# Cross attention in plain fp32 with unsplit inputs, and the first expert query's weights rounded earlier

## The chip, the cores and the metric

The kernel runs on one core of one Trainium2 chip. The metric is device time in microseconds (us) of one execution: the median over several executions, and beside it one profiled execution whose trace all rows below come from. The engines are TensorE (PE, with its weight loads as PEld), VectorE (DVE), ScalarE (ACT), GpSimd (POOL) and the queue of SyncE (SP), which issues most DMAs.

## The reference, cut to what matters

Two layers. Each runs three mixing branches, a projection `w_o` into the residual `x`, a cross attention on a memory of 256 rows, and a layer that fetches experts by index. Only the middle of a layer is touched by the change:

```python
x = x + merged @ w_o[i]
x = x + memory_cross_attention(rmsnorm(x, norm_xattn[i]), rmsnorm(mem, norm_mem[i]), xa_wq[i], xa_wkv[i], xa_wo[i])
x = x + peer_ffn(rmsnorm(x, norm_ffn[i]), peer_wq[i], peer_k1[i], peer_k2[i], peer_u[i], peer_v[i])

def memory_cross_attention(h, mem, wq, wkv, wo):      # 4 heads of 64
    q = (h @ wq).reshape(b, l, XA_HEADS, XA_HEAD_DIM)
    ...
    p = jax.nn.softmax(s, axis=-1).astype(h.dtype)
    o = jnp.einsum('bhlm,bmhd->blhd', p, v).reshape(b, l, XA_WIDTH)
    return o @ wo
```

The sequence has 256 tokens (two tiles `tt` of 128) and the model is 1024 wide (8 tiles `kt` of 128). All arithmetic is in fp32.

## The kernel before

**Weights in units.** The dense weights of a layer are 88 units of 128x1024 fp32 (512 KB), streamed by SP through `ring`, which has four slots: unit n lies in slot n % 4. A unit in `WHOLE` is multiplied as it lies, in fp32, one matmul for each tile of it, against inputs that are fp32 too. Every other unit is split: ScalarE rounds it to `w_hi` (`weights_hi`, L904, type fp32r), GpSimd subtracts to get the remainder `w_lo` (`weights_lo`, L372), the input is split the same way into a high and a low part, and `product` issues three matmuls (L405 to L407: high by high, high by low, low by high) in the place of one (L404). Before the change units 4 to 31 are whole, and from unit 32 on all are split: among them 76 to 83 (`w_o`, `U_WO`), 84 and 85 (`xa_wq`, `U_XQ`), and 86 and 87 (`xa_wo`, `U_XO`).

**The place of the change** is the chain between the mixing branches and the experts, once in each layer. Each engine executes its own instructions in the order of the code, and semaphores tie them together. In order of time:

- `w_o`: four jobs (two token tiles by two column halves) of split matmuls; `add_all(J_WO)` on VectorE adds each to `x` (L1671), then takes the sum of squares of a token tile (`row_squares`, L1141).
- The norm: ScalarE takes the root (L832), VectorE scales the rows (L1160), TensorE transposes them into PSUM banks (L417, 16 transposes).
- The query: for each half of `kt` and each token tile ScalarE writes the high part `h_hi` with the gain (`norm_hi`, L862, four instructions), and then VectorE the low part `h_lo` (`norm_T`, L1187, four instructions). `columns_T(J_XQ, ...)` multiplies; it waits for `h_lo` of both token tiles of a half. ScalarE copies the result out (`evac(J_XQ)`, L912).
- Scores (L786), softmax on VectorE (L1689 to L1697) and ScalarE (L1046), transposes of the probabilities (L793), copied by ScalarE (L1053), the product with the values (L804).
- The output: VectorE splits the result into `b_hi` and `b_lo` (`cut_in_two`, L1171 and L1173), once for each token tile; TensorE multiplies by `xa_wo` in four jobs through two PSUM banks, so the third job waits until VectorE has added the first to `x`. `add_all(J_XO)` adds and squares as above.
- The experts: norm, transposes, query (`peer_query`), keys (L551), routing on VectorE, and then eight heads of 32 gathers each (L353), whose rows VectorE multiplies (L1346) and TensorE mixes (L562).

**The weights of the expert query.** `wq` (1 MB for a head, in the buffer `zs`) is split too: ScalarE rounds it into slots 0 and 1 of `w_hi` (`peer_hi`, L1061), VectorE subtracts into `w_lo` (`query_rest`, L1329). Those slots also serve the ring. For head 0 `peer_hi` stands after cross attention's last ScalarE copy (L1053), and `query_rest` between the splits of the cross attention's output and `add_all(J_XO)`. The norm with the gain and the copy out of PSUM that the change uses in their place is written as at a layer's start, where `hT32` is made in fp32, token tile 0 by ScalarE and token tile 1 by VectorE (L1399), for `columns_T(J_U, ...)` with whole units.

## Time and profile before

| | |
|---|---|
| median of 3 executions | 2167.6 us (2166.54 to 2169.5) |
| the profiled execution's own time | 2167.82 us |
| its span, first to last instruction | 2165.8 us |
| mean granted TensorE clock | 0.939 of full speed |
| busy: PE, DVE, ACT, POOL | 83%, 70%, 45%, 42% |
| DMA queue of the gathers (software) | 536.90 MB of 655.94 MB |

A row of a timeline gives the start, the time from the first start to the last end of the instructions merged in it, the engine, the line and operation, what is written and read, how many there are (x), and in brackets how long the engine was idle before and what ended that. A wait on the chain costs time; a wait off it costs none.

### The profile page before, as it was taken

To read this page: it belongs to the slowest core of one execution; us is meant where nothing else is said; L and a number is where in the kernel's file an instruction comes from. 1 tells how busy PE (TensorE), PEld (TensorE's weight loads), DVE (VectorE), ACT (ScalarE), POOL (GpSimd) and SP (SyncE) were. 2 spreads that over 40 slices of the span, in tenths; PEclk is the share of its full clock that TensorE was granted. 3 is DMA by queue.
4 is the path that set the end of the run, shared out by engine and by line. 5 is a ranking of instruction groups with operands and counts; after the bars stand their busy time and mean duration, and the time that the engine had idled before them with its cause. 6 is when DMAs were issued, how large, how long until landed. Compare 5 with 4: busy or idle time off the path is not lost.

```text
span 2165.8 us, 26213 instructions
## 1 busy us (share of the span) xinstructions
PE 1801.4 (83%) x7458; PEld 1092.1 (50%) x7458; DVE 1523.7 (70%) x3138; ACT 975.0 (45%) x2357; POOL 909.1 (42%) x646
## 2 busy tenths in 40 slices
PE   7999987398788788787989999874887788788886
PEld 6859986344344344232568698863343343343322
DVE  6893484777877877867668835746777777778765
ACT  4447444244444444444445464342454444444443
POOL 1017673144444444444400276732444444444462
PEclk9999998699999999999999999996999999999999
DMA  5344442399999999999923344514999999999996
GB/s 199 117 146 136 147 169 94 129 421 420 421 422 422 422 422 422 422 421 421 389 84 111 123 156 131 181 59 180 421 421 422 421 422 422 422 421 422 421 421 288
DMA packets 103428, 655.94 MB, mean 303 GB/s; under 512 B 11440, under 2 KB 11440, under 8 KB 35504
## 3 DMA queue, kind: packets, MB, share of 16 engines
q0 software_dynamic: 73728, 536.90, 59.6%
q1 hardware_dynamic: 29616, 117.98, 16.2%
q8 instruction: 44, 0.72, 0.1%
q14 instruction: 40, 0.33, 0.0%
HBM read 652.74 MB, written 2.10 MB: 302 GB/s over the span
## 4 chain that ended last, share of the span: by engine, by line
PE 36%; DVE 24%; DMA 21%; issue 5%; ACT 5%; DVEq 4%; POOL 3%; ACTq 1%; POOLq 0%; SPq 0%
DMA arena<-in_table,idx 21%; PE psum L562 15%; PE psum L405 5%; DVE psum L1346 5%; PE psum L406 5%; PE psum L407 5%; PE psum L404 3%; POOL arena L353 2%; DVE arena L1537 1%; PE psum L417 1%; DVE xn L1141 1%; ACT gates L1088 1%; DVE arena L1504 1%; DVE b_hi L1171 1%; DVE arena L1642 1%
## 5 line engine op out<-in xcount | busy, mean ns | idle before, releaser
L562 PE MATMUL psum<-arena,gates 128*128 128x512 f32 x2048 | 999.0, 634 | 269.6 <-ACT gates L1088 269.2
L353 POOL DMA_INDIRECT arena<-in_table,idx x512 | 606.8, 1185 | 807.9 <-PE psum L562 598.1
L1346 DVE CUSTOM_DVE_ANT_0 psum<-arena,xn 128x1024 f32<-128x1024 f32 x512 | 631.5, 1233 | 290.4 <-DMA arena<-in_table,idx 258.7
L562 PEld LDWEIGHTS psum<-arena,gates 128*128 128x128 f32 x2048 | 386.1, 199 | 849.7 <-ACT gates L1088 485.4
L372 POOL TENSOR_TENSOR w_lo<-ring,w_hi 128x1024 fp32r<-128x1024 f32 x112 | 291.4, 2619 | 354.3 <-ACT w_hi L904 353.8
L1083 ACT ACTIVATE small<-small 128x1 f32<-128x1 f32 x512 | 102.6, 200 | 547.4 <-DVE small L1346 546.4
L405 PE MATMUL psum<-h_hi,w_hi 128*128 128x256 f32 x800 | 240.4, 301 | 4.0 <-DVE h_lo L1187 2.5
L406 PE MATMUL psum<-h_lo,w_hi 128*128 128x256 f32 x800 | 227.0, 284 | 0.0
L407 PE MATMUL psum<-h_hi,w_lo 128*128 128x256 f32 x800 | 226.7, 283 | 0.0
L1088 ACT ACTIVATE gates<-const,small 128x128 f32<-128x128 f32 x512 | 205.6, 402 | 36.9 <-PE psum L562 1.3
L904 ACT ACTIVATE w_hi<-ring 128x1024 fp32r<-128x1024 f32 x112 | 118.1, 1066 | 119.1 <-PE psum L407 102.0
L1085 ACT ACTIVATE small<-small 128x1 f32<-128x1 f32 x512 | 150.7, 294 | 36.1 <-issue 0.8
L405 PEld LDWEIGHTS psum<-h_hi,w_hi 128*128 128x128 f32 x800 | 154.0, 193 | 13.5 <-issue 10.2
L406 PEld LDWEIGHTS psum<-h_lo,w_hi 128*128 128x128 f32 x800 | 154.1, 193 | 7.2 <-issue 7.2
L407 PEld LDWEIGHTS psum<-h_hi,w_lo 128*128 128x128 f32 x800 | 154.0, 193 | 0.0
L404 PE MATMUL psum<-zs,ring 128*128 128x256 f32 x608 | 136.3, 384 | 0.4 <-DVE zs L1399 0.4
L404 PEld LDWEIGHTS psum<-zs,ring 128*128 128x128 f32 x608 | 115.8, 192 | 19.6 <-issue 4.1
L1346 DVE DVE_READ_ACCUMULATOR2_ANT small<- 128x1 f32 x512 | 72.1, 141 | 0.0
L417 PE MATMUL psum<-const,xn 128*128 128x128 f32 x144 | 30.6, 394 | 43.4 <-DVE xn L1160 33.6
L1618 DVE TENSOR_TENSOR xn<-arena,psum 128x512 f32<-128x512 f32 x8 | 5.1, 684 | 85.5 <-PE psum L736 85.5
L404 PE MATMUL psum<-ring,zs 128*128 128x512 f32 (+1 forms) x192 | 63.5, 488 | 0.0
L912 ACT ACTIVATE arena<-psum 128x512 f32<-128x512 f32 x28 | 16.7, 603 | 102.0 <-PE psum L404 76.5
(304 smaller groups left out, 2138.3 us busy)
## 6 DMA issues: line engine op xcount, KB each, us to landing
ring<-in_units SPq DMA_DIRECT2D x176, 512.0 KB, 3.5
zs<-in_wq SPq DMA_DIRECT2D x16, 1024.0 KB, 8.9
arena<-in_table,idx POOLq DMA_INDIRECT x512, 12.6
par<-in_par SPq DMA_DIRECT2D x2, 799.0 KB, 6.4
arena<-in_mem SPq DMA_DIRECT2D x1, 1024.0 KB, 6.6
x<-in_x SPq DMA_DIRECT2D x1, 1024.0 KB, 8.7
memT_scratch<-arena SPq DMA_DIRECT2D x1, 1024.0 KB, 4.1
uT<-in_g_ffn SPq DMA_DIRECT2D x2, 512.0 KB, 5.3
```

What stands on the lines that cost most here:

```text
L353: pool.indirect_dma_start(out=rows[:, k % SLOTS, :], out_offset=None, in_=table_d, in_offset=bass.IndirectOffsetOnAxis(ap=idx[:, tt, k:k + ...
L372: nc.gpsimd.tensor_tensor(w_lo[:, n % RING, :], ring[:, n % RING, :], w_hi[:, n % RING, :].bitcast(F32), ALU.subtract).then_inc(lo_ready.s ...
L404: return nc.tensor.matmul(out, a[0], b[0], start=start, stop=stop)
L405: nc.tensor.matmul(out, a[0], b[0], start=start, stop=False)
L406: nc.tensor.matmul(out, a[0], b[1], start=False, stop=False)
L407: return nc.tensor.matmul(out, a[1], b[0], start=False, stop=stop)
L562: m = nc.tensor.matmul(M[2 * tt + half][:, :], diag[:, k % 4, :], rows[:, k % SLOTS, D + half * HALF:D + (half + 1) * HALF], start=(first ...
L904: A(w_hi[:, n % RING, :], ring[:, n % RING, :], ACT.Copy).then_inc(hi_ready.sem, 1)
L1083: A(act_gelu[:, k:k + 1], act_dot[:, k:k + 1], ACT.Gelu_apprx_tanh)
L1085: A(act_w[:, k:k + 1], act_gelu[:, k:k + 1], ACT.Copy, scale=gcur[:, tt, k:k + 1])
L1088: A(diag[:, k % 4, :], ident, ACT.Copy, scale=act_w[:, k:k + 1]).then_inc(diag_ready.sem, 1)
L1346: V.tensor_tensor_reduce(out=junk, in0=rows[:, s, 0:D], in1=xn[:, tt, :], scale=1.0, scalar=0.0, op0=ALU.mult, op1=ALU.add, accum_out=act_ ...
```

## The change

- Units 84 to 87 join `WHOLE`: `xa_wq` and `xa_wo` are multiplied in fp32 as they lie, and the splits of these four units on ScalarE and GpSimd are gone. Their ring slots come free when TensorE has used them, and no longer when GpSimd has.
- The query's input is `hx32`, in fp32: token tile 0 written by ScalarE, token tile 1 by VectorE, each straight from the transposes. The output's input is `ox32`, one copy for each token tile in the place of a split.
- `peer_hi(0)` stands before the norm of cross attention, behind a wait for 82 used units of the layer (`U_WO + 6`).
- `query_rest(L, 0)` stands before the copies of the cross attention's output.
- The semaphores' counts for each layer follow (`hi_made` 10 for 14, `hT_ready` 8 for 12).

```diff
-WHOLE = range(U_UQKVX, U_GAB)
+WHOLE = [*range(U_UQKVX, U_GAB), *range(U_XQ, UNITS)]
...
+        hx32, ox32 = cut(arena, 5120, KT, SEQ), cut(arena, 7168, 2, SEQ)
...
-                weights_lo(WHOLE[-1] + 1, UNITS)
+                weights_lo(U_GAB, U_XQ)
...
+                        elif src is xT:
+                            pe.wait_ge(hx_tile0.sem, at(hx_tile0, kt // 4 + 1))
+                            pe.wait_ge(hx_tile1.sem, at(hx_tile1, kt // 4 + 1))
...
-                columns_T(J_XQ, U_XQ, hT, ready=4)
+                columns_T(J_XQ, U_XQ, xT, ready=0)
...
-                    rows_N(lambda tt: job(J_XO + 2 * c + tt), U_XO + c, 1, 2, HALF, bT,
+                    rows_N(lambda tt: job(J_XO + 2 * c + tt), U_XO + c, 1, 2, HALF, (ox32,),
...
-                weights_hi(U_XQ + 3)
+                weights_hi(U_XQ)
+                act.wait_ge(unit_used.sem, unit_used.at(L, U_WO + 6))
+                peer_hi(0)
                 norm_root(ms_ready.at(L, 3), 1)
-                norm_hi(lambda k: xT_full.at(L, 8 + k), pr("g_x"))
+                for half in range(2):
+                    act.wait_ge(xT_full.sem, xT_full.at(L, 8 + 2 * half + 1))
+                    for k in range(4):
+                        kt = 4 * half + k
+                        i = A(hx32[:, kt, 0:P], M[half][:, k * P:(k + 1) * P], ACT.Copy, scale=pr("g_x")[:, kt:kt + 1])
+                    i.then_inc(hx_tile0.sem, 1)
...
-                act.wait_ge(unit_used.sem, unit_used.at(L, U_XO))
-                peer_hi(0)
...
-                norm_T(lambda k: hi_made.at(L, 6 + k), pr("g_x"))
+                for half in range(2):
+                    dve.wait_ge(xT_full.sem, xT_full.at(L, 8 + 2 * half + 2))
+                    for k in range(4):
+                        kt = 4 * half + k
+                        i = TS(hx32[:, kt, P:2 * P], M[2 + half][:, k * P:(k + 1) * P], pr("g_x")[:, kt:kt + 1], None,
+                               ALU.mult)
+                    i.then_inc(hx_tile1.sem, 1)
...
+                query_rest(L, 0)
                 for tt in range(TT):
                     dve.wait_ge(ox_full.sem, ox_full.at(L, tt + 1))
                     ts = slice(tt * P, (tt + 1) * P)
-                    cut_in_two(b_hi[:, 0:2, ts], b_lo[:, 0:2, ts],
-                               M[2 + tt][:, 0:2 * P].rearrange("p (j t) -> p j t", j=2)).then_inc(ox_ready.sem, 1)
-                query_rest(L, 0)
+                    V.tensor_copy(ox32[:, :, ts], M[2 + tt][:, 0:2 * P].rearrange("p (j t) -> p j t", j=2)).then_inc(
+                        ox_ready.sem, 1)
                 add_all(J_XO)
```

ScalarE from the end of the `w_o` weights to the expert query's norm, before (line 904 is `weights_hi`, 862 the high part, 912 the copy out of the query, 1061 `peer_hi`):

```order
L904 ACTIVATE w_hi<-ring 128x1024 x17
L832 ACT_TABLE_LOAD
L832 ACTIVATE small<-small 128x2
L862 ACTIVATE h_hi<-psum,par 128x128 x16
L904 ACTIVATE w_hi<-ring 128x1024
L912 ACTIVATE arena<-psum 128x512
...
L1053 ACTIVATE arena<-psum 128x512 x4
L1061 ACTIVATE w_hi<-zs 128x2048
L832 ACT_TABLE_LOAD
```

And with the change (911, 1058, 919, 1072 and 928 are the same places in the new numbering):

```order
L911 ACTIVATE w_hi<-ring 128x1024 x14
L928 ACTIVATE w_hi<-zs 128x2048
L839 ACT_TABLE_LOAD
L839 ACTIVATE small<-small 128x2
L1058 ACTIVATE arena<-psum,par 128x128 x8
L919 ACTIVATE arena<-psum 128x512
...
L1072 ACTIVATE arena<-psum 128x512 x4
L839 ACT_TABLE_LOAD
```

Three roundings of units leave the run ahead of the root and one stands no longer behind the norm; the rounding of `wq` moves from behind the last copies to before the table load of the root; 16 small copies become 8.

VectorE from the second softmax scaling to the first addition of the cross attention's output, before (1697 is the scaling, 1171 and 1173 the split, 1329 `query_rest`, 1671 the addition):

```order
L1697 TENSOR_TENSOR arena<-arena,small 128x1024
L1171 CAST b_hi<-psum 128x2x128
L1173 TENSOR_TENSOR b_lo<-psum,b_hi 128x2x128
L1171 CAST b_hi<-psum 128x2x128
L1173 TENSOR_TENSOR b_lo<-psum,b_hi 128x2x128
L1329 TENSOR_TENSOR w_lo<-zs,w_hi 128x2048
L1671 TENSOR_TENSOR x<-x,psum 128x512
```

And with the change:

```order
L1715 TENSOR_TENSOR arena<-arena,small 128x1024
L1341 TENSOR_TENSOR w_lo<-zs,w_hi 128x2048
L1721 COPY arena<-psum 128x2x128 x2
L1683 TENSOR_TENSOR x<-x,psum 128x512
```

The subtraction of `wq` now stands ahead of what waits for TensorE, and two copies stand where two splits stood.

TensorE over the same stretch with the change, from the transposes of the norm to those of the next norm (419 the transposes, 406 the single fp32 product, 793 scores, 800 transposes of probabilities, 811 values):

```order
L419 MATMUL psum<-const,xn 128x128 x16
L406 MATMUL psum<-arena,ring 128x256 x16
L793 MATMUL psum<-kvx,arena 128x256 x8
L800 MATMUL psum<-const,arena 128x128 x16
L811 MATMUL psum<-arena,kvx 64x128 x16
L406 MATMUL psum<-ring,arena 128x512 x8
L419 MATMUL psum<-const,xn 128x128 x16
```

The 16 products of 256 columns stood before as 48 (16 each at lines 405, 406 and 407), and the 8 of 512 columns as 24; nothing else moved on TensorE.

## Rows read from the trace of the kernel before

**Rows 1.** The page's chain that ended last, by engine.

```profile
PE 36%; DVE 24%; DMA 21%; issue 5%; ACT 5%; DVEq 4%; POOL 3%; ACTq 1%; POOLq 0%; SPq 0%
```

**Rows 2.** Timeline of ScalarE: query copies of heads 1 and 7, each layer.

```profile
444.73 0.60 ACT L1065 ACTIVATE gates<-psum 128x512 f32<-128x512 f32 x1 [7.42 <-PE psum L407]
...
934.99 0.60 ACT L1065 ACTIVATE gates<-psum 128x512 f32<-128x512 f32 x1 [3.79 <-PE psum L407]
...
1519.31 0.60 ACT L1065 ACTIVATE gates<-psum 128x512 f32<-128x512 f32 x1 [7.36 <-PE psum L407]
...
2009.04 0.60 ACT L1065 ACTIVATE gates<-psum 128x512 f32<-128x512 f32 x1 [5.14 <-PE psum L407]
```

**Rows 3.** Timeline of VectorE after the output projection, layer 0.

```profile
348.10 0.69 DVE L1671 TENSOR_TENSOR x<-x,psum 128x512 f32<-128x512 f32 x1 [8.83 <-PE psum L407]
348.92 2.48 DVE L1141 CUSTOM_DVE_ANT_0 xn<-x 128x1024 f32<-128x1024 f32 x1
...
351.33 0.68 DVE L1671 TENSOR_TENSOR x<-x,psum 128x512 f32<-128x512 f32 x1
352.14 1.23 DVE L1141 CUSTOM_DVE_ANT_0 xn<-x 128x1024 f32<-128x1024 f32 x1
```

**Rows 4.** Timeline of GpSimd, the same stretch.

```profile
347.94 2.38 POOL L372 TENSOR_TENSOR w_lo<-ring,w_hi 128x1024 fp32r<-128x1024 f32 x1 [0.32 <-ACT w_hi L904]
```

**Rows 5.** Timeline of ScalarE from the output projection to the expert norm.

```profile
344.08 1.06 ACT L904 ACTIVATE w_hi<-ring 128x1024 fp32r<-128x1024 f32 x1 [1.66 <-PE psum L407]
...
356.09 4.24 ACT L862 ACTIVATE h_hi<-psum,par 128x128 fp32r<-128x128 f32 x16 [2.24 <-PE psum L417]
...
366.16 0.60 ACT L912 ACTIVATE arena<-psum 128x512 f32<-128x512 f32 x1 [4.88 <-PE psum L407]
...
377.76 1.90 ACT L1061 ACTIVATE w_hi<-zs 128x2048 fp32r<-128x2048 f32 x1
```

**Rows 6.** Timeline of TensorE: transposes, query, output; the expert norm of layer 1.

```profile
354.94 3.68 PE L417 MATMUL psum<-const,xn 128*128 128x128 f32 x16 [5.51 <-DVE xn L1160]
359.57 0.36 PE L405 MATMUL psum<-h_hi,w_hi 128*128 128x256 f32 x1 [0.96 <-DVE h_lo L1187]
...
361.55 0.39 PE L405 MATMUL psum<-h_hi,w_hi 128*128 128x256 f32 x1 [0.31 <-DVE h_lo L1187]
...
365.85 0.28 PE L407 MATMUL psum<-h_hi,w_lo 128*128 128x256 f32 x1
...
380.25 0.47 PE L405 MATMUL psum<-w_hi,b_hi 128*128 128x512 f32 x1 [0.16 <-issue]
...
382.84 0.39 PE L407 MATMUL psum<-w_hi,b_lo 128*128 128x512 f32 x1
...
1464.95 4.02 PE L417 MATMUL psum<-const,xn 128*128 128x128 f32 x16 [4.77 <-DVE xn L1162]
```

**Rows 7.** Timeline of TensorE at the start of layer 1.

```profile
1095.81 3.63 PE L417 MATMUL psum<-const,xn 128*128 128x128 f32 x16 [4.24 <-DVE xn L1160]
1099.27 7.07 PE L404 MATMUL psum<-zs,ring 128*128 128x256 f32 x32
```

**Rows 8.** Half-microsecond windows of TensorE: busy, granted clock, DMA share, GB/s.

```profile
358.50:359.00 0.50, 0.11 (x1) 0.93 0.00 0
...
1471.00:1471.50 0.50, 0.50 (x5) 0.69 0.00 0
```

**Rows 9.** Timeline of VectorE around the cross attention's output, layers 0 and 1.

```profile
379.22 0.42 DVE L1171 CAST b_hi<-psum 128x256 fp32r<-128x256 f32 x1 [4.02 <-PE psum L804]
...
380.96 2.28 DVE L1329 TENSOR_TENSOR w_lo<-zs,w_hi 128x2048 fp32r<-128x2048 f32 x1
...
385.63 0.69 DVE L1671 TENSOR_TENSOR x<-x,psum 128x512 f32<-128x512 f32 x1 [1.19 <-PE psum L407]
...
388.41 1.23 DVE L1141 CUSTOM_DVE_ANT_0 xn<-x 128x1024 f32<-128x1024 f32 x1
...
1452.44 0.42 DVE L1171 CAST b_hi<-psum 128x256 fp32r<-128x256 f32 x1 [2.79 <-PE psum L804]
```

More of the change, by code:

```diff
@@ L78 @@
 ROW = 2 * D
-WHOLE = range(U_UQKVX, U_GAB)
+WHOLE = [*range(U_UQKVX, U_GAB), *range(U_XQ, UNITS)]
 SPLIT = UNITS - len(WHOLE)
 def split_no(n):
-    return n if n < WHOLE[0] else n - len(WHOLE)
+    return n if n < U_UQKVX else n - (U_GAB - U_UQKVX)
 class Signal:
@@ L235, in build @@
         xn_ready = sig("xn_ready", 8, 2)
-        xT_full, hi_made, hT_ready = sig("xT_full", 16, 4), sig("hi_made", 14, 2), sig("hT_ready", 12, 2)
+        xT_full, hi_made, hT_ready = sig("xT_full", 16, 4), sig("hi_made", 10, 2), sig("hT_ready", 8, 2)
         hT32_late = sig("hT32_late", 2)
+        hx_tile0, hx_tile1 = sig("hx_tile0", 2), sig("hx_tile1", 2)
         tile_done = sig("tile_done", 7)
@@ L445, in _ @@
             ALLP = slice(None)
+            xT = (hx32,)
             def tile_T(out, w, i, kts, src, k0=0, ready=None):
@@ L537, in peer_query @@
                     if first and half == 0 and kt % 4 == 0:
-                        pe.wait_ge(hT_ready.sem, hT_ready.at(L, 10 + kt // 2))
+                        pe.wait_ge(hT_ready.sem, hT_ready.at(L, 6 + kt // 2))
                     q = slice(kt * SEQ + half * P, kt * SEQ + (half + 1) * P)
@@ L898, in weights_hi @@
                 def weights_hi(upto):
-                    for n in range(max(made[0], WHOLE[-1] + 1), min(upto, UNITS)):
+                    for n in range(max(made[0], U_GAB), min(upto, U_XQ)):
                         act.wait_ge(unit_in[n % RING].sem, unit_in[n % RING].at(L, 16 * (n // RING + 1)))
@@ L916, in _, with peer_hi @@
                 norm_hi(lambda k: xT_full.at(L, k), pr("g_mix"), hT32, (0,))
+                def peer_hi(h):
+                    act.wait_ge(wq_in.sem, wq_in.at(L, h * 16 + 16))
+                    A(w_hi[:, 0:2, :], wq, ACT.Copy).then_inc(wq_hi.sem, 1)
                 def turns(c):
@@ L1054, in _ @@
                           M[(4, 0)[tt] + kb][:, :], ACT.Copy).then_inc(pTx_ready.sem, 1)
-                assert made[0] == UNITS
-                def peer_hi(h):
-                    act.wait_ge(wq_in.sem, wq_in.at(L, h * 16 + 16))
-                    A(w_hi[:, 0:2, :], wq, ACT.Copy).then_inc(wq_hi.sem, 1)
+                assert made[0] == U_XQ
                 def query_out(h):
@@ L1709, in _ @@
                 norm_rows(x, root_ready.at(L, 4), gain=gnat)
-                norm_T(lambda k: hi_made.at(L, 10 + k), None)
+                norm_T(lambda k: hi_made.at(L, 6 + k), None)
                 dve.wait_ge(sk_ready.sem, sk_ready.at(L, 1))
```

## Prediction

> **What bounds the kernel now.** I read the chain that ended last first [rows 1]: TensorE 36%, VectorE 24%, DMA 21%. No engine bounds the kernel alone, so each stage has to be read by itself. The experts take most of the span, and there the gathers set the pace. From the query copy of head 1 to that of head 7 layer 0 takes 934.99 - 444.73 = 490.3 us and layer 1 takes 2009.04 - 1519.31 = 489.7 us [rows 2]: the expert stage has a length of its own, whatever lies ahead of it. Work saved ahead of it moves it as a whole and should be kept. The change lies ahead of it, once in each layer, in a stretch that is one serial chain: TensorE stood idle 5.51 us ahead of the transposes, from 349.43 on, for VectorE; ScalarE's copy of the query waited 4.88 us for TensorE; VectorE waited 4.02 us for the product with the values [rows 5, 6, 9]. So here a shorter step of any engine on the chain counts fully. Three steps of it change.
>
> **1. The sum of squares beside GpSimd (removed contention).** The sum of squares takes 1.23 us where it runs alone and 2.48 us at 348.92 [rows 3]. In that moment GpSimd makes the low part of unit 86, from 347.94 to 350.32 [rows 4]. Such an instruction alone would have ended at 350.15, and TensorE had finished its last `w_o` product by 349.43 [rows 6], so the next addition, at 351.33 [rows 3], waited for VectorE alone. With units 84 to 87 whole GpSimd's last subtraction is that of unit 83, three before this one at 2.72 us apart, and it is over before 343. VectorE then takes 1.23 us: 2.48 - 1.23 = 1.25 us saved per layer.
>
> **2. The query.** Before, ScalarE's copy out of it starts at 366.16, 11.2 us after the first transpose at 354.94 [rows 5, 6]. ScalarE made 16 high parts in 4.24 us, VectorE the low parts behind them, and TensorE waited for these twice, 0.96 and 0.31 us; from 361.55 to 365.85 it then issued 36 products at 0.12 us, of 48 in all. The new form stands in the trace, at the start of layer 1, with the same 16 transposes and the same division of the copies over the two engines: the first fp32 product starts 1099.27 - 1095.81 = 3.46 us after the first transpose, and 32 products take 7.07 us without a break, 0.22 us each [rows 7]. So one fp32 product replaces three at 0.12 us: 16 x 0.22 = 3.5 us, and with 0.2 us until ScalarE sees it the copy starts 3.46 + 3.5 + 0.2 = 7.2 us after the first transpose, 4.0 us earlier than now.
>
> That holds where the clock has risen by then. The transposes take 0.23 us each in both places, at a granted clock of 0.5, which is 1.2 GHz. In layer 0's cross attention the clock rose to 2.4 GHz in the window from 358.50, 3.6 us after the first transpose; in layer 1's expert norm, whose transposes start at 1464.95, in the window from 1471.00, more than 6 us after [rows 6, 8]. Now the products start 1.1 us earlier after the transposes than at 359.57, so a late rise is paid for, at half of each microsecond that it is late. I take 0.5 us for it, near the early rises, since those are in the nearest places: 4.0 - 0.5 = 3.5 us per layer. The bounds: 4.0 us, and with all 16 products at 1.2 GHz, 16 x 0.43 = 6.9 in the place of 3.5, 0.6 us.
>
> The Trainium skill says in "FP8 and Floating Point Precision", section TensorE Precision Notes, that true fp32 takes four passes through the array. By that an fp32 product would cost four of the 0.12 us and the query would save nothing; by the row of this form, 0.22 us, it costs about two, and I go by the row.
>
> **3. From the values to the second sum of squares.** Before: first `b_hi` at 379.22, last sum of squares from 388.41 to 389.64, 10.4 us [rows 9]. In it lie the split (high and low, TensorE starts 1.03 us after 379.22), the output's jobs of 6 products at 0.235 us (380.25 to 382.84 is eleven steps) [rows 6], and `query_rest`, 2.28 us from 380.96, which holds up the first addition and with it, through the PSUM bank, the third job. After, with t = 0 at the copy:
> - the copy takes 0.42 us as the cast does; TensorE starts at about 0.5;
> - no row has an fp32 product of 512 columns here that I would rest on; by twice the 0.22 us it is 0.44, so a job of two takes 0.9 us: jobs one and two end at 1.4 and 2.3;
> - VectorE adds the first from 1.65 to 2.3, so job three starts at 2.4 and ends at 3.3, with 0.2 us to VectorE, 3.5; the second addition is done by then;
> - from the third addition to the end nothing changes: 389.64 - 385.63 = 4.0 us [rows 9]. The fourth job, ready by 4.4, is covered by the sum of squares ahead of its addition.
>
> End at 7.5: 10.4 - 7.5 = 2.9 us saved per layer. If the product is as dear as at 1.2 GHz (0.87 us each) the three jobs take 2.6 us more, and 0.3 us is left: the lower bound. The upper is 2.9 plus 0.2.
>
> **What is costed at nothing.** `query_rest` (2.28 us) now lies in the idle time ahead of the copies: 4.02 us in layer 0, 2.79 us in layer 1 [rows 9]; it fits, in layer 1 by 0.5 us. Without that cover at most 2.28 us come back, 1.5 if those transposes run at full clock. `peer_hi(0)`, 1.90 us, waits for unit 81, which released ScalarE at 344.08 [rows 5]; it ends near 346.0, behind it stands a table load, and the root is not wanted before VectorE's second sum of squares ends at 353.37 [rows 3]. Uncovered it would cost 1.9. Behind it on ScalarE stands only that root. SP: the slots of units 84 to 87 come free at their use, some up to 20 us later than now, for units of the next layer's memory keys, wanted at that layer's end, some 600 us on; the second head's `wq` is asked for some 5 us earlier, in a stretch with idle DMA. Four subtractions and four roundings of units less per layer are off the chain but for step 1. Head 0's transposes and query stay as they are.
>
> **The sum.** 1.25 + 3.5 + 2.9 = 7.65 us per layer, 15.3 us for two. The profiled execution took 2167.8 us (span 2165.8), 0.2 us from the median 2167.6: 2167.8 - 15.3 = **2152.5 us**, 0.7% faster. A measurement of this kernel tells about 0.2% (4.3 us) from no change.
>
> **The rivals.**
> - *The clock stays low through the query* in both layers: TensorE no longer pauses between transposes and products, so they come before the rise. For it: the rise at over 6 us in layer 1's expert norm [rows 8]. Against it: 3.6 us in this very place, and 3.4 us at layer 1's start [rows 7]. Then step 2 gives 0.6 us: 1.25 + 0.6 + 2.9 = 4.75, twice is 9.5: 2158.3 us. Chance 0.18.
> - *The sum of squares stays long*, because its 2.48 us have another reason than GpSimd, such as the DMAs landing then. Against it: no DMA slows the others of its kind so. Step 1 is gone: 2155.0 us. Chance 0.08.
> - *Four passes*, as by the page above: 0.48 us for 256 columns, 0.96 for 512. Step 2 then gives 11.2 - (3.46 + 7.7 + 0.2) = -0.2, step 3 with three jobs of 1.9 gives -0.1, and the layer is left with 1.0: 2165.8 us, no change. The row of 0.22 us is of the same operands' types and shape. Chance 0.03.
> - *Slower, by the same mechanism with the low clock*: with m the time of a 256-column fp32 product the layer's saving is about 14.5 - 28 m (16 of them in the query, 12 in three jobs of the output); it is positive at 0.22 and at 0.43 and changes sign at m = 0.52. Only four passes at 1.2 GHz, 0.96 us, reach it: 12.4 us lost per layer, 2192.6 us. Nothing in the trace shows such a product; the chance of 0.03 stands for this and for a first head that falls into step worse than now, of which [rows 2] show no sign.
> - *As forecast*: 0.62. The rest, 0.06, is the cover of `query_rest` lost or partly so (2.28 us per layer back, 2157.1 us).
>
> **Numbers.** The range reaches from 2149.5 us (step 2 at 4.0, step 3 at 3.1, and 0.7 us from earlier rises in the later transposes, 9.1 per layer) to 2158.5 us (the low clock). Faster by over 0.2%: 0.93; within 0.2%: 0.04; slower: 0.03. Low-clock cases stay on the faster side.
>
> **What the profile after would show.** The first sum of squares behind `w_o` at 1.23 us, with no work of GpSimd later than the subtraction of unit 83. Sixteen fp32 products behind the transposes with hardly a pause, and ScalarE's copy 7.2 to 8.2 us after the first transpose (10.5: the clock stayed low). `query_rest` inside VectorE's wait for the values, and 7.5 us from the first copy to the end of the second sum of squares. ScalarE's rounding of `wq` at about 344, and the root no later than now relative to its cause. Heads 1 to 7 again 490 us apart. I would be wrong if the fp32 product takes more than 0.3 us at full clock, if VectorE's copy comes late behind `query_rest`, or if the expert stage gives the time back.

## The result and the profile after

| | before | with the change |
|---|---|---|
| median, same chip | 2168.24 us (2164.87 to 2172.65, 6 runs) | 2158.74 us (2158.29 to 2159.37, 6 runs) |
| ratio, 95% interval | | 0.996 (0.9949 to 0.997) |
| profiled execution: time, span | 2167.82, 2165.8 us | 2159.33, 2157.5 us |
| mean granted clock | 0.939 | 0.940 |

The change makes the kernel 0.4% faster, by 9.5 us between these medians. The forecast was 15.1 us from median to median, 2152.5 us, with a range up to 2158.5: too much was expected. The profiled executions differ by 8.3 us in span, and all views below are of them.

VectorE after the output projection in layer 0, with the change (start, duration, line, what is written and read), answers to [rows 3]:

```profile
348.12 0.69 DVE L1683 TENSOR_TENSOR x<-x,psum 128x512 f32<-128x512 f32 x1 [8.83 <-PE psum L409]
348.94 1.23 DVE L1153 CUSTOM_DVE_ANT_0 xn<-x 128x1024 f32<-128x1024 f32 x1
...
350.90 1.23 DVE L1153 CUSTOM_DVE_ANT_0 xn<-x 128x1024 f32<-128x1024 f32 x1
```

The sum of squares takes 1.23 us where it took 2.48, and the stretch starts at the same time as before. GpSimd's last subtraction before it, where [rows 4] had one at 347.94:

```profile
339.80 2.40 POOL L374 TENSOR_TENSOR w_lo<-ring,w_hi 128x1024 fp32r<-128x1024 f32 x1 [0.31 <-ACT w_hi L911]
```

TensorE in layer 0 (L419 transposes, L406 the plain fp32 product, L800 transposes of the probabilities, L811 values); it answers to [rows 6]:

```profile
353.70 3.68 PE L419 MATMUL psum<-const,xn 128*128 128x128 f32 x16 [4.26 <-DVE xn L1172]
357.17 7.76 PE L406 MATMUL psum<-arena,ring 128*128 128x256 f32 x32
365.62 2.00 PE L793 MATMUL psum<-kvx,arena 64*128 64x256 f32 x16 [0.69 <-ACT arena L919]
371.96 1.77 PE L800 MATMUL psum<-const,arena 128*128 128x128 f32 x8 [4.34 <-DVE arena L1715]
374.06 1.83 PE L800 MATMUL psum<-const,arena 128*128 128x128 f32 x8 [0.34 <-DVE arena L1715]
375.83 2.02 PE L811 MATMUL psum<-arena,kvx 128*64 128x128 f32 x32
377.78 7.13 PE L406 MATMUL psum<-ring,arena 128*128 128x512 f32 x16
```

Here is what the forecast missed. The query has 16 plain products, as the order of instructions ahead of the prediction says (`x16`), and the trace has **32 records** of them; the output has 8 products and 16 records. The transposes have one record each. So a plain fp32 product leaves two records of 0.22 us: 7.76 / 16 = 0.48 us in layer 0, where the clock rose during them, and 7.14 / 16 = 0.45 us at full clock (a row of experiment 8 below). The scores and values, also plain fp32, show the same: 8 and 16 issued, 16 and 32 records. The `x32` in [rows 7] were 16 products as well.

ScalarE, same layer: the early rounding of `wq`, the copy out of the query; then the query copies of head 0 in layer 0 and of the heads that answer to [rows 2]:

```profile
344.04 1.92 ACT L928 ACTIVATE w_hi<-zs 128x2048 fp32r<-128x2048 f32 x1 [4.32 <-PE psum L409]
...
352.42 0.20 ACT L839 ACTIVATE small<-small 128x2 f32<-128x2 f32 x1 [5.16 <-DVE small L1158]
...
364.97 0.60 ACT L919 ACTIVATE arena<-psum 128x512 f32<-128x512 f32 x1 [7.26 <-PE psum L406]
...
399.17 0.60 ACT L1079 ACTIVATE gates<-psum 128x512 f32<-128x512 f32 x1 [5.44 <-PE psum L409]
...
441.66 0.60 ACT L1079 ACTIVATE gates<-psum 128x512 f32<-128x512 f32 x1 [7.05 <-PE psum L409]
...
933.36 0.60 ACT L1079 ACTIVATE gates<-psum 128x512 f32<-128x512 f32 x1 [4.87 <-PE psum L409]
...
1510.01 0.60 ACT L1079 ACTIVATE gates<-psum 128x512 f32<-128x512 f32 x1 [6.83 <-PE psum L409]
...
1999.38 0.60 ACT L1079 ACTIVATE gates<-psum 128x512 f32<-128x512 f32 x1 [3.79 <-PE psum L409]
```

The query's copy starts 364.97 - 353.70 = 11.3 us after the first transpose: before 11.2, forecast 7.2 to 8.2. Heads 1 to 7 are 491.7 and 489.4 us apart (before 490.3 and 489.7), so the expert stage kept its length within 1.4 us.

VectorE around the cross attention's output, answering to [rows 9]:

```profile
373.93 2.28 DVE L1341 TENSOR_TENSOR w_lo<-zs,w_hi 128x2048 fp32r<-128x2048 f32 x1
377.01 0.42 DVE L1721 COPY arena<-psum 128x256 f32<-128x256 f32 x1 [0.80 <-PE psum L811]
...
379.80 0.69 DVE L1683 TENSOR_TENSOR x<-x,psum 128x512 f32<-128x512 f32 x1 [1.49 <-PE psum L406]
381.51 0.69 DVE L1683 TENSOR_TENSOR x<-x,psum 128x512 f32<-128x512 f32 x1 [1.03 <-PE psum L406]
383.23 0.69 DVE L1683 TENSOR_TENSOR x<-x,psum 128x512 f32<-128x512 f32 x1 [1.03 <-PE psum L406]
...
386.02 1.23 DVE L1153 CUSTOM_DVE_ANT_0 xn<-x 128x1024 f32<-128x1024 f32 x1
```

`query_rest` lies in the gap and leaves 0.80 us of it. But VectorE now waits 1.03 us for each job of two fp32 products. From the first copy to the end of the last sum of squares it takes 387.25 - 377.01 = 10.2 us; before 10.4, forecast 7.5.

Two windows of TensorE with the clock's rise in the query, layers 0 and 1 (window, its length, busy, granted clock, DMA share, GB/s), answering to [rows 8]:

```profile
358.50:359.00 0.50, 0.50 (x4) 0.94 0.00 0
...
1426.50:1427.00 0.50, 0.50 (x2) 0.56 0.00 0
```

The first window is nearly all at full clock and the second nearly all at half. So the clock rose from 1.2 to 2.4 GHz 4.9 us after the first transpose in layer 0, and 3.9 us after the one in layer 1 (at 1423.01). Before, it rose 3.6 and 4.4 us after.

**Where the 8.3 us are.** I cut the spans at the first sum of squares behind `w_o` and at head 0's query copy, in each layer. Before and after: ahead of the stretch 348.92 and 348.94 us; layer 0's stretch 52.92 and 50.23; between the stretches 1021.53 and 1019.07; layer 1's stretch 52.54 and 49.50; behind it 689.9 and 689.8. So 5.7 us were gained in the changed stretches and 2.5 between them, where nothing was changed.

Some 1.6 of these 2.5 us come at the start of layer 1's `w_o`, where the lead of the kernel with the change grows from 3.6 to 5.1 us over the same instructions. TensorE there, before:

```profile
1399.60:1406.60 7.00, 6.34 (x15) 0.51 0.22 72
```

and with the change, 3.6 us earlier:

```profile
1396.00:1403.00 7.00, 6.30 (x22) 0.76 0.24 76
```

The granted clock is 0.51 in the one and 0.76 in the other, and 7 x 0.25 = 1.75 us: the clock accounts for that part. The other 0.9 us was not traced.

The 5.7 us, by row starts (layer 0 and layer 1): sum of squares 1.25 and 1.25; first transpose to query copy -0.05 and 0.52; query copy to first output copy 1.02 and -0.03; the output 0.18 and 0.17; last sum of squares to head 0's query copy 0.28 and 1.13. So steps 2 and 3 together gave 0.8 us in both layers, and step 1 gave 2.5. The other 2.4 us lie in two parts in which TensorE's work is the same in both kernels, and there the clock differs. TensorE from 372 to 379 us, before:

```profile
372.00:379.00 7.00, 5.71 (x34) 0.52 0.00 0
```

and with the change:

```profile
372.00:379.00 7.00, 6.66 (x51) 0.76 0.00 0
```

At layer 1's expert norm, where the 1.13 us lie, it is 0.51 before (1464.50 to 1471.50) and 0.76 with the change (1457.50 to 1464.50).

### The profile page after: what moved, and what is told of

It is laid out like the page before. It is cut to its first block, busy times and chain, and to the rows that moved or that the text cites. A ratio compares the mean times of both kernels' runs of the same rounds, so it can differ in the third digit from the quotient of the medians.

```text
span 2157.5 us, 26057 instructions
## 1 busy us (share of the span) xinstructions
PE 1806.5 (84%) x7410; PEld 1087.1 (50%) x7410; DVE 1517.6 (70%) x3118; ACT 963.5 (45%) x2333; POOL 889.2 (41%) x638
## 4 chain that ended last, share of the span: by engine, by line
PE 37%; DVE 23%; DMA 20%; ACT 5%; issue 5%; DVEq 4%; POOL 3%; ACTq 2%; POOLq 0%; SPq 0%
DMA arena<-in_table,idx 19%; PE psum L569 15%; DVE psum L1358 5%; PE psum L407 5%; PE psum L408 4%; PE psum L409 4%; PE psum L406 4%; POOL arena L355 2%; ACTq L1089 1%; DVE arena L1549 1%; ACT L1097 1%; PE psum L419 1%; DVE xn L1153 1%; ACT gates L1102 1%; ACT small L1099 1%
## 5 line engine op out<-in xcount | busy, mean ns | idle before, releaser
L374 POOL TENSOR_TENSOR w_lo<-ring,w_hi 128x1024 fp32r<-128x1024 f32 x104 | 271.6, 2631 | 329.0 <-ACT w_hi L911 328.5
L407 PE MATMUL psum<-h_hi,w_hi 128*128 128x256 f32 x768 | 230.2, 300 | 1.4 <-POOL w_lo L374 1.2
L408 PE MATMUL psum<-h_lo,w_hi 128*128 128x256 f32 x768 | 217.3, 283 | 0.0
L409 PE MATMUL psum<-h_hi,w_lo 128*128 128x256 f32 x768 | 217.2, 283 | 0.0
L911 ACT ACTIVATE w_hi<-ring 128x1024 fp32r<-128x1024 f32 x104 | 109.3, 1063 | 107.7 <-PE psum L409 88.5
L407 PEld LDWEIGHTS psum<-h_hi,w_hi 128*128 128x128 f32 x768 | 147.2, 192 | 9.7 <-issue 7.8
L408 PEld LDWEIGHTS psum<-h_lo,w_hi 128*128 128x128 f32 x768 | 147.3, 192 | 7.2 <-issue 7.2
L409 PEld LDWEIGHTS psum<-h_hi,w_lo 128*128 128x128 f32 x768 | 147.2, 192 | 0.0
L406 PE MATMUL psum<-zs,ring 128*128 128x256 f32 x608 | 136.2, 384 | 0.4 <-DVE zs L1411 0.4
L406 PEld LDWEIGHTS psum<-zs,ring 128*128 128x128 f32 x608 | 115.5, 192 | 19.7 <-issue 4.1
L406 PE MATMUL psum<-ring,zs 128*128 128x512 f32 (+1 forms) x192 | 63.5, 488 | 0.0
L419 PE MATMUL psum<-const,xn 128*128 128x128 f32 x144 | 29.5, 380 | 40.2 <-DVE xn L1172 31.1
```

The costliest lines, as they stand in the source:

```text
L374: nc.gpsimd.tensor_tensor(w_lo[:, n % RING, :], ring[:, n % RING, :], w_hi[:, n % RING, :].bitcast(F32), ALU.subtract).then_inc(lo_ready.s ...
L406: return nc.tensor.matmul(out, a[0], b[0], start=start, stop=stop)
L407: nc.tensor.matmul(out, a[0], b[0], start=start, stop=False)
L408: nc.tensor.matmul(out, a[0], b[1], start=False, stop=False)
L409: return nc.tensor.matmul(out, a[1], b[0], start=False, stop=stop)
L911: A(w_hi[:, n % RING, :], ring[:, n % RING, :], ACT.Copy).then_inc(hi_ready.sem, 1)
```

## The experiments

Theory A: a plain fp32 product of 256 columns takes 0.44 us, so it is no shorter than the three split ones (3 x 0.12 = 0.36), and steps 2 and 3 give nearly nothing at equal clock. Theory B: the product takes 0.22 us as forecast, and something else hides the gain.

L0 and L1 name the stretch of layer 0 and of layer 1 as cut above.

**1. The query's products twice.** Each is added a second time, so the query is doubled.

```diff
+                    if src is xT:
+                        product(out, both(w, ALLP, slice(q, q + P)), both(src, ALLP, k0 + kt, ALLP), kt == 0, False)
...
-                                 kt == 0, kt == kts - 1)
+                                 kt == 0 and src is not xT, kt == kts - 1)
```

> The changed kernel with each of the 16 fp32 products of the cross attention's query issued twice into the same accumulation; the query comes out doubled, the rest is as it was. Theory A (a single fp32 product is two records of the trace, 0.22 us each for 256 columns, so 0.44 us a product): 64 records in each layer, 7.0 us more per layer between the first transpose and ScalarE's copy (18.2 us in the place of 11.2 and 10.7), 14 us more in all, 2172 to 2174 us. Theory B (a product costs 0.22 us and the missing gain went to the low clock): 3.5 us more per layer, 7 us in all, about 2166 us, with windows at the low clock inside the products.

Measured: 2174.35 us (2172.44 to 2180.17, 5 runs), ratio to before 1.0033 (1.0018 to 1.0049). TensorE, layer 0:

```profile
355.31 3.68 PE L419 MATMUL psum<-const,xn 128*128 128x128 f32 x16 [4.27 <-DVE xn L1174]
358.77 15.05 PE L406 MATMUL psum<-arena,ring 128*128 128x256 f32 x64
```

32 products issued, 64 records, and 7.3 us more than with 16 (the copy starts 18.55 us after the first transpose instead of 11.27; in layer 1 17.7 instead of 10.7). Each added product costs 0.44 to 0.46 us, and the time is 0.4 us above the 2172 to 2174 us of theory A. Theory A stands and B falls.

**2. GpSimd out of the way, all else as before the change.**

```diff
-                weights_hi(U_XQ + 3)
+                weights_hi(U_XQ + 2)
```

> The kernel before with one number changed: unit 86 is rounded behind the cross attention's norm, with unit 87, and so GpSimd subtracts nothing while VectorE takes the sum of squares behind w_o. If GpSimd's work beside it made the 2.48 us: 1.23 us, 1.25 us per layer less, about 2.5 us faster than before (2165.7), if no clock change elsewhere adds to it. If DMAs or something else made it: 2.48 us stays and the time is that of before.

Measured: 2166.51 us (2163.98 to 2168.97, 11 runs), ratio 0.9991 (0.9982 to 1.0). VectorE, layer 0:

```profile
350.78 1.23 DVE L1141 CUSTOM_DVE_ANT_0 xn<-x 128x1024 f32<-128x1024 f32 x1
```

Holding back one rounding of ScalarE, and with it one subtraction of GpSimd, takes the 1.25 us away in both layers. The rounding itself had ended before the sum of squares began (346.80 + 1.06 us, against 348.92), so GpSimd's work beside it is the cause. Of the 2.5 us expected the medians show 1.0, and their interval, 0 to 3.9 us, holds both. L0 got no shorter, 53.26 us against 52.92: the clock there rose 8.8 us after the first transpose and not 3.6, and from the second sum of squares to the query's copy it took 15.28 us and not 14.02. In layer 1 it rose 4.0 us after, that part took 13.65, and L1 is 1.6 us shorter.

**3. The change without its two moves.** `peer_hi(0)` and `query_rest` stand where they stood before.

```diff
-                act.wait_ge(unit_used.sem, unit_used.at(L, U_WO + 6))
-                peer_hi(0)
...
+                peer_hi(0)
...
-                query_rest(L, 0)
                 for tt in range(TT):
                     dve.wait_ge(ox_full.sem, ox_full.at(L, tt + 1))
...
+                query_rest(L, 0)
                 add_all(J_XO)
```

> The changed kernel with the rounding and the subtraction of the first expert query's weights put back where they stood: fp32 cross attention alone. Theory A: an output job of two fp32 products takes 1.75 us, two jobs 3.5 us, so the subtraction of 2.28 us behind the second copy hides nearly wholly behind them; from the first copy to the end of the second sum of squares about 10.6 us against 10.2 with the moves, 0.4 us per layer lost, about 2159.6 us. Theory B (0.9 us a job): the subtraction stands on the path, 1.9 us per layer lost, about 2162.5 us.

Measured: 2161.14 us (2159.24 to 2166.67, 7 runs), ratio 0.9976 (0.9965 to 0.9988). VectorE, layer 0:

```profile
376.67 0.42 DVE L1719 COPY arena<-psum 128x256 f32<-128x256 f32 x1 [3.05 <-PE psum L811]
...
378.02 2.29 DVE L1340 TENSOR_TENSOR w_lo<-zs,w_hi 128x2048 fp32r<-128x2048 f32 x1
380.23 0.68 DVE L1682 TENSOR_TENSOR x<-x,psum 128x512 f32<-128x512 f32 x1
381.18 0.69 DVE L1682 TENSOR_TENSOR x<-x,psum 128x512 f32<-128x512 f32 x1 [0.26 <-PE psum L406]
```

The part takes 387.07 - 376.67 = 10.4 us with `query_rest` in it and 10.2 without. The subtraction is hidden here too: it runs while TensorE makes the first two jobs, of 1.7 us each. By these rows the move is worth 0.16 us a layer. The median is 2.4 us above the change's and lies between the two theories' times (2159.6 and 2162.5), with executions 7.4 us apart; the rows decide, and the rest of the 2.4 us is not traced. Part of it can be the clock: from the last sum of squares to head 0's query copy layer 1 takes 14.3 us here and 13.2 with the moves, over the same work.

**4. The output split again**, query plain, moves kept.

```diff
-WHOLE = [*range(U_UQKVX, U_GAB), *range(U_XQ, UNITS)]
+WHOLE = [*range(U_UQKVX, U_GAB), *range(U_XQ, U_XO)]
...
-                    rows_N(lambda tt: job(J_XO + 2 * c + tt), U_XO + c, 1, 2, HALF, (ox32,),
+                    rows_N(lambda tt: job(J_XO + 2 * c + tt), U_XO + c, 1, 2, HALF, bT,
```

> The changed kernel with the output weights (units 86 and 87) and their input split again, the query still fp32, the moves kept; these two units are rounded while TensorE multiplies the query. Theory A: three jobs of 1.41 us in the place of three of 1.75, less 0.5 us for the second half of the split, so from the first copy to the end of the second sum of squares 9.5 us in the place of 10.2: about 0.7 us per layer faster, 2157.3 us. Theory B: jobs of 1.41 us in the place of 0.9: 1.5 us per layer and the split's 0.5 slower, about 2162.5 us.

Measured: 2159.27 us (2156.63 to 2162.55, 6 runs), ratio 0.9965 (0.9953 to 0.9977). From the first split at 377.28 to the end of the second sum of squares it takes 9.4 us, and 9.4 in layer 1, against 10.2 with the plain products: jobs follow each other 1.36 us apart instead of 1.72. So by the rows making `xa_wo` whole costs 0.8 us a layer. The median shows no such gain: 2157.3 us was expected, and 2159.27 is 0.5 above the change's, with executions 5.9 us apart. The stretches are 0.6 us shorter and 0.5 us longer than the change's (49.64 and 50.00 us). The move of `query_rest` pays only beside the split output: 10.4 us there before, 9.4 now.

**5. All split, with the moves and without GpSimd's late subtraction.** Against experiment 4 the query differs, and one thing more: the rounding of `wq` (`peer_hi(0)`) stands behind the query's copy here and ahead of the norm there.

```diff
-                weights_hi(U_XQ + 3)
+                weights_hi(U_XQ + 2)
...
                 evac(J_XQ, qxT)
+                peer_hi(0)
...
+                query_rest(L, 0)
                 for tt in range(TT):
                     dve.wait_ge(ox_full.sem, ox_full.at(L, tt + 1))
```

> All four units split as before the change; unit 86 rounded after the query's copy; wq rounded ahead of the norm and query_rest ahead of the output's split. Against the kernel with only the output split (2159.3 us) it differs in the query alone. Theory A (a plain fp32 product of 256 columns takes 0.44 us, three split ones 0.36): the query's copy starts 11.2 to 11.3 us after the first transpose as with the plain product, and the total is within 2 us of 2159.3 plus up to 1 us a layer where the clock rises later, so 2159 to 2163. Theory B (the plain product takes 0.22 us): the query is 3.5 us a layer longer than with the plain product, total 2166. From the copy or split to the end of the second sum of squares both expect 9.4 us. I lean to 2161.

Measured: 2165.98 us (2164.09 to 2171.81, 12 runs), ratio 0.9996 (0.9987 to 1.0005). I leaned to 2161, and the time is the one written down for theory B: experiment 4, with the plain query, is 6.7 us faster in all, although its products are no shorter. L0 and L1 are 52.59 and 52.64 us here, 49.64 and 50.00 in experiment 4. TensorE in layer 0, the split query first (its transposes of the probabilities):

```profile
374.19 4.08 PE L793 MATMUL psum<-const,arena 128*128 128x128 f32 x16 [4.65 <-DVE arena L1696]
```

and the same place in experiment 4:

```profile
372.23 1.76 PE L801 MATMUL psum<-const,arena 128*128 128x128 f32 x8 [4.35 <-DVE arena L1716]
...
374.33 1.84 PE L801 MATMUL psum<-const,arena 128*128 128x128 f32 x8 [0.34 <-DVE arena L1716]
```

Of the 2.8 us a layer about 1.0 lies before the query's copy, 1.2 to 1.3 in the softmax, probabilities and values, and 0.5 in the expert query. Of the second part 0.3 us is the rounding of `wq`. ScalarE in layer 0 here:

```profile
367.39 1.90 ACT L1044 ACTIVATE w_hi<-zs 128x2048 fp32r<-128x2048 f32 x1
...
370.60 0.47 ACT L1052 ACTIVATE arena<-psum,small 128x256 f32<-128x256 f32 x1
```

The first exponential starts 3.71 us after the query's copy (at 366.89), and 3.40 us after it in experiment 4. For the rest of these two parts both kernels issue the same work, so theory A needed a second half: most of the difference comes through the granted clock. The clock's windows in layer 0 with the split query, and then in experiment 4:

```profile
358.00:360.00 2.00, 1.04 (x5) 0.50 0.00 0
360.00:362.00 2.00, 2.00 (x11) 0.50 0.03 8
362.00:364.00 2.00, 2.00 (x15) 0.73 0.00 0
```

```profile
358.00:360.00 2.00, 2.00 (x9) 0.79 0.03 8
360.00:362.00 2.00, 2.00 (x11) 1.00 0.00 0
```

With the split query the clock rises 8.6 us after the first transpose, in both layers; with the plain one 4.9 and 5.3 us after it. The split query leaves TensorE idle for 0.96 us behind the transposes and the plain one does not. That pause alone does not decide it. Before the change the clock rose 3.6 and 4.4 us after, with transposes that start 1.2 us later behind `w_o`; and experiment 2, with the same instructions as experiment 5 from the first sum of squares to the query's copy, has a rise 8.8 us after in layer 0 and 4.0 us after in layer 1. Over all traces up to here the split query saw a late rise (8.6 to 8.8 us) in three of six stretches, and the plain one in none of eight (3.9 to 5.6 us). So the split query is open to a late rise but does not always have it. What decides I leave open; the experiments below hold the clock up instead.

**6 and 7. The clock held up.** Into experiment 4's kernel, 32 transposes of a constant into an unused PSUM bank while TensorE would wait: once, ahead of the norm's transposes (6), or also ahead of those of the probabilities and of the expert norm (7).

```diff
+            def warm(n):
+                for _ in range(n):
+                    nc.tensor.transpose(M[5][:, 0:P], cst("later"), ident)
...
+                warm(32)
                 transposes(lambda k: xn_ready.at(L, 4 + k), xT_full)
```

> The kernel with only the output split, and 32 transposes of a constant into an unused PSUM bank in TensorE's idle time ahead of the cross attention norm's transposes. Theory A (at equal clock the change's gain in the query is nothing, and the granted clock is the lever): the 16 transposes then run at 0.12 us (1.8 instead of 3.7 us) and the query's copy starts about 9.3 us after the first of them instead of 11.3, 1.9 us a layer, 2155.5 us. Rival (the clock falls whatever TensorE does in that gap, or the 32 run over the end of it): no gain, or up to 3 us a layer lost if they all run at 1.2 GHz (32 x 0.23 = 7.4 us in a gap of 4.3): 2165.

> As the run before, and 32 such transposes also ahead of the transposes of the probabilities and ahead of those of the expert norm. Theory A: each place gives its 16 transposes 1.8 us back, and the expert query behind the third place runs at full clock throughout; about 5.5 us a layer, 2148 us. Rival: the clock falls anyway and each filler of 7.4 us at 1.2 GHz overruns a gap of 4.3: up to 9 us a layer lost, 2178.

Measured: one place 2160.28 us (2159.27 to 2162.83, 5 runs), ratio 0.9968 (0.9955 to 0.998); three places 2156.66 us (2153.70 to 2161.87, 6 runs), ratio 0.9949 (0.9935 to 0.9963). TensorE with three, layer 0:

```profile
354.04 3.65 PE L426 MATMUL psum<-const 128*128 128x128 f32 x32
...
358.46 2.19 PE L420 MATMUL psum<-const,xn 128*128 128x128 f32 x16 [0.77 <-DVE xn L1181]
...
375.27 1.09 PE L808 MATMUL psum<-const,arena 128*128 128x128 f32 x8 [0.70 <-DVE arena L1724]
```

The fillers fit into the waits, and the norm's 16 transposes take 2.19 us where they took 3.68. The query's part got 1.5 us shorter in both kernels (second sum of squares to copy, 14.08 to 12.61 us in layer 0). With one filler only, the next low stretch of the clock came at the probabilities and took 1.0 of it back (13.07 us for that part, 12.05 without any filler); with three it takes 11.30. L0 is 46.80 and L1 47.72 us, 5.1 us less than in experiment 4. Both expectations asked for more, 2155.5 and 2148 us. The stretches with one filler are 0.4 us shorter in all than in experiment 4 and the median is 1.0 us longer; with three only 2.6 of the 5.1 us show in the medians. Experiment 9 shows a fall of the clock far ahead of the stretch that both profiled executions had.

**8. The split query under fillers**: the kernel of experiment 5 with the same three fillers.

> All four units split (the kernel of the second call that had the query split and the moves), with the same three fillers of 32 transposes. It differs from the kernel with three fillers and the plain query (2156.7 us) in the query alone, and the granted clock should be at 2.4 GHz in both. Theory A2 (the plain query's gain of 2.8 us a layer over the split one came from the granted clock, as its products are no shorter): the query's copy starts 9.3 to 9.8 us after the first transpose, as with the plain product's 9.8, and the total is within 1.5 us of 2156.7, so 2155 to 2158. Rival (the plain query is better by itself, by its fewer instructions and waits): the gap of 6.7 us between the two without fillers stays, 2162 to 2164.

Measured: 2158.81 us (2156.92 to 2159.74, 5 runs), ratio 0.9956 (0.9943 to 0.997): 2.1 us above the plain query under the same fillers, where 6.7 lay between the two without, and outside both ranges written down. But that comparison flatters the split query: several executions with the plain one seem to have lost some 4 us far ahead of the stretch (experiment 9), and against the kernel of experiment 9 the gap is 6.4 us. So the medians do not show that equal clock closes the gap. In the profiled stretches it is 3.7 us of 5.6 (L0 49.04, L1 49.13). The copy starts 11.77 us after the first transpose, not 9.3 to 9.8 as expected. TensorE in layer 0:

```profile
354.67 2.19 PE L417 MATMUL psum<-const,xn 128*128 128x128 f32 x16 [0.77 <-DVE xn L1167]
358.84 0.35 PE L405 MATMUL psum<-h_hi,w_hi 128*128 128x256 f32 x1 [1.98 <-DVE h_lo L1194]
```

and its clock in a window behind that:

```profile
359.50:363.00 3.50, 3.50 (x19) 0.53 0.00 0
```

Full clock shortens the transposes, but not the 16 small instructions each of ScalarE and VectorE that make high and low parts. TensorE waits 1.98 us for them, and then the clock falls after all, in the query's own products. So the expectation missed because its condition, full clock in both, was not met: half of 3.5 us is 1.75 us, and 11.77 less these is 10.0, near the plain query's 9.8. With the 0.3 us of the `wq` rounding behind the copy these are the two differences in the rows up to the values; that a split query at full clock throughout would close the rest was not run. The plain query has half as many copies, divided over the two engines. Its first product waits 0.44 us and its clock stays at 1.00. TensorE in the kernel of experiment 9:

```profile
355.05 2.19 PE L420 MATMUL psum<-const,xn 128*128 128x128 f32 x16 [0.76 <-DVE xn L1182]
357.68 7.14 PE L407 MATMUL psum<-arena,ring 128*128 128x256 f32 x32 [0.44 <-DVE arena L1711]
```

**9. A fourth filler**, of 7 transposes, ahead of attention's scores.

```diff
+                warm(7)
                 for j in (J_Q, J_Q + 1, J_KV):
                     out_of(j)
```

> The kernel with three fillers and the plain query, and 7 more such transposes in a pause of 0.95 us ahead of attention's scores, near 73 us of the layer. In the profiled execution of the kernel with three fillers the granted clock fell to 0.5 there at 75.7 us and cost 4.3 us; in others it did not fall. Theory: the pause decides it, and with it filled the clock stays at 1.00 there in every execution: median 2153 us, and a scatter of executions narrower than the 8 us of the kernel with three. Rival (the fall has another cause or moves elsewhere): 2156.7 us and the same scatter.

Measured: 2152.42 us (2151.73 to 2154.18, 5 runs), ratio 0.993 (0.9917 to 0.9944), where 2153 was expected, the fastest kernel of the study, 6.3 us below the change. The executions lie within 2.5 us, where those with three fillers lay within 8.2. TensorE around the place with three fillers (a pause, and the clock behind it):

```profile
72.90:73.90 1.00, 0.05 (x2) 1.00 0.00 0
...
76.00:77.00 1.00, 1.00 (x4) 0.50 0.00 0
```

and with the fourth:

```profile
72.90:73.90 1.00, 0.78 (x7) 1.00 0.47 33
...
76.00:77.00 1.00, 1.00 (x7) 1.00 0.08 16
```

In the profiled execution with three fillers the stretch began 4.5 us later than in experiment 4, at 353.69 and not 349.18, from this fall on. Of the ten traces with this pause unfilled, two show the fall: this one and that of experiment 6. That the filler prevents it is therefore made likely by the median, 0.6 us from the one expected, and not shown by one trace without it. The narrower scatter proves little by itself: with the pause unfilled the six executions of the change lie within 1.1 us, and the five of experiment 8 within 2.8. The part between the two stretches is 1015.9 us here and 1018.4 with three fillers. At the start of layer 1's `w_o`, where the clock falls in all ten other traces and stays at 1.00 in this one, the lead over the kernel with three fillers grows from 2.5 to 5.9 us. Why it stays up there is open.

## Why the prediction was wrong, step by step

- **What bounds the kernel**: right. The stretch is a serial chain, and the expert stage has a length of its own.
- **Step 1, the sum of squares**: right, 1.25 us a layer as forecast, and the cause is shown by experiment 2. Experiment 2 also shows that this gain can be lost again to a later rise of the clock, as in its layer 0, which the forecast did not price. The Trainium skill says in "SBUF — State Buffer", section SBUF: two separate sides, that an instruction of VectorE with two SBUF inputs and one of GpSimd that reads SBUF exclude each other for the whole instruction. The rows of before agree: GpSimd's subtraction ended at 350.32, and the sum of squares, begun at 348.92, at 351.40, 1.08 us later, where it takes 1.23 alone.
- **Step 2, the query: here it failed.** "One fp32 product replaces three at 0.12 us: 16 x 0.22 = 3.5 us". The term was mis-sized by a factor of two, since I took the 32 records of [rows 7] for 32 products, while one job of two units of eight tiles has 16. The product takes 0.44 us, 16 of them 7.1. The order of instructions ahead of the prediction says 8 and 16 for scores and values too, so the count could have been checked on the trace of before. Measured for the step: -0.05 and 0.52 us where 3.5 were forecast.
- **Step 3, the output: the same term.** A product of 512 columns takes 0.86 us, as jobs of two follow each other 1.72 us apart, and not 0.44. Measured: 0.18 and 0.17 us for 2.9. The lower bound of 0.3, "as dear as at 1.2 GHz", was this price, reached for another reason. At 0.16 us a layer the hidden `query_rest` gives all of it.
- **The weighing of the four passes**: wrong. The Trainium skill's four passes for true fp32 ("FP8 and Floating Point Precision", TensorE Precision Notes) would be 0.48 us, an estimate from the 0.12 of one; measured 0.44. The Trainium skill agreed with the row once the row's records were counted rightly. Its rival had the two steps nearly right (-0.2 and -0.1 against -0.05 or 0.52 and 0.2 measured) and its time wrong, 2165.8 us against 2158.7, because it priced instructions alone.
- **What that rival lacked** is the clock. Of the 8.3 us, 2.4 lie in parts of the stretches in which TensorE's work is the same in both kernels and 1.6 at layer 1's `w_o`, and in all of them the low clock lasts longer before the change. In experiments 4 and 5, with nearly equal instruction times, the stretches differ by 2.8 us a layer: the clock rises 3 to 4 us earlier with the plain query, and differs in what follows. Only 0.3 us of it has another known cause. Between before and the change the rise in the query itself came no earlier (3.6 and 4.4 us before, 4.9 and 3.9 with the change). I had priced a late rise as a loss of 0.5 us, and looked for no gain behind the query.
- **The rival of the low clock** names 2158.3 us, close to the 2158.7 measured, but by chance: it took the products to be twice as long because of 1.2 GHz. The windows show the clock rising 4.9 and 3.9 us after the first transpose, as the main line had it.
- **Costed at nothing**: right for `peer_hi(0)` (344.04 to 345.96, the root at 352.42 waits for VectorE), and for `query_rest` (0.80 us of the gap left in layer 0), and the expert stage kept its length within 1.4 us. But the move of `query_rest` gave only 0.16 us a layer: the plain jobs hide it by themselves.
- **The slower rival** asked for a product above 0.52 us; at 0.44 it is 0.08 below that point. By its own formula, 14.5 - 28 m, a layer saves 2.2 us at 0.44, and 2.7 and 3.0 were measured in the stretches. By prices alone it was nearer than I thought.

## What to carry to other kernels

Before a duration from a row of many is divided by its count, the count is to be set against the instructions in the code: here one plain fp32 product leaves two records, and a transpose in fp32 one. At full clock plain fp32 costs more TensorE time than three split products (0.44 to 0.36 us), so by its own length it costs, as in the output (0.8 us a layer). In the query it cost nothing in its place, since the splitting on the other engines had made TensorE wait, and it was spared the late rises of the clock that the split form met in three of six stretches. And a wait of TensorE has a second price, the slower clock behind it: about a hundred transposes of a constant a layer, put into waits, made experiment 4's kernel 6.9 us faster (2159.27 to 2152.42), more than steps 2 and 3 of the change gave.

## What the runs showed of the hardware that I had not expected

- A plain fp32 matmul takes 0.44 us for 256 columns and 0.86 us for 512 at full clock, 3.7 times the 0.12 and 0.235 us of one split product.
- Small pauses can be followed by a fall of the granted clock. With waits of 0.76 and 0.44 us in the query it stayed at 1.00; behind a wait of 1.98 us it was 0.53 for 3.5 us. A pause of 0.95 us ahead of attention's scores was followed by a fall in two of ten traces; in the one with the pause filled there was none.
- Transposes alone hold the clock up: 32 of a constant took 3.65 us, 0.114 each, and the 16 real ones behind them 2.19 instead of 3.68 us.
- The same instructions can meet the clock's rise at different moments: 8.8 and 4.0 us after the first transpose in the two layers of experiment 2.
